# Two-block transformer kernel: first mixer's projection divided around transposes, gated rows turned bank by bank

## The edit

In the first mixer, the projection of u for tile 0 is divided: its pieces 0 to 3 run ahead of the last eight transposes of attention weights, the pieces 4 to 7 behind them. Later, the gated rows are turned into banks 2 and 7; TensorE now signals after each bank, VectorE copies a bank as soon as it is signalled, and the output projection of tile 0 takes pieces 4 and 5 (of both output halves) after the first copy and 6 and 7 after the second. A wait of the second block for the same semaphore counts one more.

```diff
--- before.py
+++ after.py
@@ -674,11 +674,13 @@
                                     start=i == 0, stop=True, skip_group_check=True)
             ins.then_inc(scores_done, 1)
 
-            def project_half(t, to, at):
-
-                for k in range(KD):
-                    ins = pe.matmul(bank[to][:, :], xT[:, k, t * P:(t + 1) * P], w_in[:, k, at:at + G1], start=k == 0, stop=k == KD - 1)
-                ins.then_inc(proj_done, 1)
+            def project_half(t, to, at, ks=range(KD)):
+
+                for k in ks:
+                    ins = pe.matmul(bank[to][:, :], xT[:, k, t * P:(t + 1) * P], w_in[:, k, at:at + G1], start=k == 0, stop=k == KD - 1,
+                                    skip_group_check=True)
+                if ks[-1] == KD - 1:
+                    ins.then_inc(proj_done, 1)
 
 
             pe.wait_ge(w_g_in, 16)
@@ -692,6 +694,8 @@
 
                     pe.wait_ge(neg_max, 2)
                 if j == 0:
+                    pe.wait_ge(w_u_wsT_in, 32)
+                    project_half(0, 0, W_QKV, range(0, 4))
                     pe.wait_ge(prob_ready, 2)
                     pe.wait_ge(ug_biased, 2)
                 for hh in range(NQ):
@@ -699,8 +703,7 @@
                     ins = pe.transpose(bank[t_bank[j][hh // 4]][:, (hh % 4) * P:(hh % 4 + 1) * P], src, ident)
                 ins.then_inc(pT_done, 1)
 
-            pe.wait_ge(w_u_wsT_in, 32)
-            project_half(0, 0, W_QKV)
+            project_half(0, 0, W_QKV, range(4, KD))
             pe.wait_ge(pT_ready, 3)
             for pair in range(NQ // 2):
                 kv = pair // 2 * HD
@@ -742,10 +745,13 @@
                 for t in range(TT):
                     ins = pe.transpose(bank[(2, 7)[c // 2]][:, (c % 2) * T + t * P:(c % 2) * T + (t + 1) * P],
                                        u_nat[:, t, c * P:(c + 1) * P], ident)
-            ins.then_inc(sguT_done, 1)
+                if c % 2:
+                    ins.then_inc(sguT_done, 1)
+            pe.wait_ge(sguT_ready, 1)
+            project_out(0, range(4, 6))
             pe.wait_ge(sguT_ready, 2)
-            for t in range(TT):
-                project_out(t, range(4, KD))
+            project_out(0, range(6, KD))
+            project_out(1, range(4, KD))
 
             def keep_warm(to, times):
 
@@ -1730,7 +1736,7 @@
                              quad(tt, 0)[half][:, 0:T].rearrange("p (i v) -> p i v", i=NP2)).then_inc(y2_ready, 1)
             y_deviation(1)
             tail_upper("out", 0)
-            act.wait_ge(sguT_done, 2)
+            act.wait_ge(sguT_done, 3)
             for b in range(2):
                 act.copy(ya_parts[0][:, 2 * b:2 * b + 2, :], bank[6 + b][:, :].rearrange("p (i t) -> p i t", i=2)).then_inc(sguT_ready, 1)
             for k in range(1, 4):
@@ -1904,8 +1910,8 @@
                 dve.wait_ge(bias_cast, n)
                 dve.scalar_tensor_tensor(out=bias_all[0:BIAS_ROWS, :], in0=bias_parts[0:BIAS_ROWS, :], scalar=const(f"drop{n}")[0:BIAS_ROWS, :],
                                          in1=bias_all[0:BIAS_ROWS, :], op0=ALU.mult, op1=ALU.add).then_inc(bias_less, 1)
-            dve.wait_ge(sguT_done, 1)
             for b in range(2):
+                dve.wait_ge(sguT_done, b + 1)
                 dve.tensor_copy(mixT[:, 4 + 2 * b:6 + 2 * b, :], bank[(2, 7)[b]][:, :].rearrange("p (k t) -> p k t", k=2)).then_inc(sguT_ready, 1)
 
             mix_bank = [[0, 1], [5, 6]]
```

## The program it belongs to

```python
def chunked_spatial_gating(u, g, ln_g, ln_b, w_s, b_s):
    ...
    u = jax.nn.gelu(u)
    g = jax.nn.gelu(g).reshape(B, S, N_GMLP_GROUPS, GMLP_GROUP_DIM)
    g = layer_norm(g, ln_g.reshape(N_GMLP_GROUPS, GMLP_GROUP_DIM), ln_b.reshape(N_GMLP_GROUPS, GMLP_GROUP_DIM))
    ...
    mixed = jnp.einsum('gts,bcsgd->bctgd', w, g) + b_s.T[None, None, :, :, None]
    return u * mixed.reshape(B, S, GMLP_WIDTH)

def token_mixer(x, w_in, b_in, sinks, ln_v_g, ln_v_b, w_spatial, b_spatial, w_out, b_out):
    proj = x @ w_in + b_in
    ...
    attn = sliding_window_attention(q, k, v, sinks)
    sgu = chunked_spatial_gating(u, g, ln_v_g, ln_v_b, w_spatial, b_spatial)
    return jnp.concatenate([attn, sgu], axis=-1) @ w_out + b_out
```

## The kernel as it stood

| | |
|---|---|
| median of 3 runs | 1477.11 us (1475.54 to 1477.27) |
| the profiled execution | 1473.65 us, span 1471.9 us |
| PE busy | 1393.5 us (95%) |
| DVE, ACT, POOL busy | 535.4, 341.7, 90.3 us |
| chain that ended last | PE 66%, DMA 28%, DVE 3%, ACT 2% |
| waits of PE at L841 for expert weights in ring | 23.4 us |
| HBM | 489.54 MB read, 333 GB/s over the span |

### Profiler output for the unedited kernel

How to read it: one execution, slowest core, us unless ns; L and a number is a source line. 1 busy time by engine, 2 the same in 40 slices (tenths; PEclk the granted TensorE clock), 3 DMA queues, 4 the chain that set the end, 5 groups by cost and what they waited for, 6 DMA issues and landing times.

```text
span 1471.9 us, 23690 instructions
## 1 busy us (share of the span) xinstructions
PE 1393.5 (95%) x10108; PEld 777.6 (53%) x10108; DVE 535.4 (36%) x980; ACT 341.7 (23%) x504; POOL 90.3 (6%) x44
## 2 busy tenths in 40 slices
PE   8999999999999999899889998998999999999998
PEld 6543333333333333333333333333979999899997
DVE  1763121111211211121112111212989658777767
ACT  0531011000100110010001000101766543444452
POOL 0000000000000000000000000002000050133232
PEclk9999999999999999999999999999999999999999
DMA  9699999999999999999999999999444123255552
GB/s 360 245 395 408 429 426 428 427 429 428 428 428 428 429 429 428 428 427 428 427 428 429 428 428 428 428 429 417 167 151 158 37 82 150 95 190 187 182 197 86
DMA packets 45125, 491.38 MB, mean 334 GB/s; under 512 B 5008, under 2 KB 5520, under 8 KB 13488
## 3 DMA queue, kind: packets, MB, share of 16 engines
q1 hardware_dynamic: 44928, 490.48, 81.2%
q10 hardware_dynamic: 144, 0.13, 0.0%
HBM read 489.54 MB, written 1.05 MB: 333 GB/s over the span
## 4 chain that ended last, share of the span: by engine, by line
PE 66%; DMA 28%; DVE 3%; ACT 2%; POOL 0%; issue 0%; SPq 0%; DVEq 0%; ACTq 0%
DMA ring<-in_w_exp 20%; PE bank L841 16%; PE bank L870 10%; PE bank L898 8%; PE bank L899 8%; PE bank L900 8%; DMA work<-in_w_exp 5%; DMA spare<-in_w_exp 3%; PE bank L800 3%; PE bank L788 2%; PE bank L729 2%; PE bank L650 1%; PE bank L680 1%; PE bank L808 1%; ACT spare L1487 1%; PE bank L861 1%
## 5 line engine op out<-in xcount | busy, mean ns | idle before, releaser
L841 PE MATMUL bank<-ring,spare 128*64 128x512 f32 x1344 | 302.2, 596 | 23.7 <-DMA ring<-in_w_exp 23.4
L2016 DVE TENSOR_SCALAR work<-bank 128x512 f32<-128x512 f32 x32 | 22.1, 691 | 740.5 <-PE bank L841 740.5
L841 PEld LDWEIGHTS bank<-ring,spare 128*64 128x64 f32 x1344 | 92.7, 136 | 219.8 <-issue 160.5
L870 PE MATMUL bank<-ring,spare 128*64 128x512 f32 x672 | 148.8, 595 | 14.7 <-ACT spare L1487 14.7
L899 PE MATMUL bank<-work_parts,ring_parts 128*128 128x256 f32 x568 | 158.1, 278 | 0.0
L1483 ACT ACTIVATE work<-work 128x512 f32<-128x512 f32 x32 | 20.2, 631 | 535.5 <-DVE work L2016 535.5
L841 PE MATMUL bank<-work,spare 128*64 128x512 f32 x576 | 129.7, 595 | 9.7 <-DMA work<-in_w_exp 9.7
L899 PEld LDWEIGHTS bank<-work_parts,ring_parts 128*128 128x128 f32 x568 | 107.0, 188 | 1.1
L870 PEld LDWEIGHTS bank<-ring,spare 128*64 128x64 f32 x672 | 46.9, 137 | 103.1 <-issue 90.3
L898 PE MATMUL bank<-hn_hi,ring_parts 128*128 128x256 f32 x352 | 98.1, 279 | 0.0
L900 PE MATMUL bank<-hn_hi,ring_parts 128*128 128x256 f32 x352 | 96.5, 274 | 0.0
(11 more groups left out here) (467 smaller groups left out, 1982.3 us busy)
## 6 DMA issues: line engine op xcount, KB each, us to landing
ring<-in_w_exp SPq DMA_DIRECT2D x126, 2048.0 KB, 34.6
work<-in_w_exp SPq DMA_DIRECT2D x54, 2048.0 KB, 34.9
spare<-in_w_exp SPq DMA_DIRECT2D x12, 2048.0 KB, 31.4
ring<-in_ffn_up SPq DMA_DIRECT2D x22, 1024.0 KB, 4.9
ring<-in_ffn_down SPq DMA_DIRECT2D x22, 512.0 KB, 3.5
ring<-in_w_in SPq DMA_DIRECT2D x2, 2048.0 KB, 17.2
ring<-in_w_out SPq DMA_DIRECT2D x4, 1024.0 KB, 16.7
ring<-in_w_k SPq DMA_DIRECT2D x4, 1024.0 KB, 16.5
```

The lines of the kernel that those rows point to most:

```text
L841: ins = pe.matmul(to[n2 * CAP:(n2 + 1) * CAP, :], x_e[:, 2 * j + kk, :], w[:, b, kk, n2 * BANK:(n2 + 1) * BANK], start=False, stop=j == UP ...
L870: ins = pe.matmul(y_bank[n2 * CAP:(n2 + 1) * CAP, :], hidT[:, k % 4, k // 4 * CAP:(k // 4 + 1) * CAP], w[:, kk, n2 * BANK:(n2 + 1) * BANK] ...
L2016: dve.tensor_scalar(gt, bank[4][:, :], LIMIT, None, ALU.min).then_inc(gt_ready, 1)
```

## Measured

The edit hardly moved the run time (-0.2%).

The changed kernel took 1473.98 us (median of 20 runs, 1472.93 to 1475.98), the kernel before 1477.14 us (20 runs, 1475.54 to 1478.45). The ratio is 0.998, 95% interval 0.9974 to 0.9986: 2.1 to 3.8 us less.

What follows compares the result with a forecast made beforehand. It took TensorE as the engine on the path ahead of the expert loop, and transfers as the loop's bound. About 1.6 and 1.05 us from two stops gave 2.6 us: 1477.1 - 2.6 = 1474.5 us, range 1473.0 to 1476.4.

Steps and rivals of the forecast that it cites:

- First stop: TensorE's 1.58 us idle before the last eight attention-weight transposes; filled by half the u projection, attention starts about 1.6 us earlier.
- That the transposes may come later because their copies stay hidden: Last attention-weight transposes come some 2 us later; their copies are out before the projection's second half is done.
- Second stop: TensorE's 1.38 us wait for copies of turned rows; earlier first copy and waiting for one copy save about 1.05 us.
- The later completion of the first output bank costs nothing: Token tile 0's first output bank completes 1.75 us later than it could; the second, as before, ends last.
- The loop keeps the gain: Expert loop, bound by transfers: loads and TensorE move forward together, so the whole 2.6 us should be kept.
- The forecast's way to a slower end: Expert loop's transfers lose half a per cent of their rate: 4.5 us, giving 1479 us; chance of over 0.2% slower 0.04.

Runs made afterwards that it cites:

- a second comparison: Both kernels run again, each unchanged: changed kernel 1472.85 us (10 runs), ratio to the kernel before 0.9985.

## Looking back

### Why the prediction was right, and where its terms were off

The prediction said 1474.5 us, 2.6 us below 1477.1, in a range of 1473.0 to 1476.4. The 20 runs gave 1473.98 against 1477.14 us, 3.16 us less (ratio 0.998, interval 0.9974 to 0.9986); a second comparison gave 2.63 us less (0.9985, 0.9976 to 0.9995). The chances were 0.59 for a change within 0.2% and 0.37 for faster by more. The medians of the 20 runs give 0.21%, those of the second comparison 0.18%, so the result stands on the line between the two.

**The main cause** is that TensorE, the engine on the path through the first mixer, lost two stops. From the second group of transposed attention weights to the first transposes of h it took 52.88 us before and 50.08 us after, 2.80 us less, in each of two profiles of each kernel. With the projection divided alone the stretch took 51.11 us (1.77 us less), with the copies bank by bank alone 51.85 us (1.03 us less); the two add up to the whole. With all of the new code but the old waits it took 52.88 us again, and the kernel's time did not differ from before (ratio 0.9999, 0.9989 to 1.0008).

**First stop, forecast 1.6 us: right in mechanism, too small in size.** The last eight transposes of attention weights waited for VectorE's bias add, and the profile showed 1.58 us of idle time before them; filling it with half of the u projection shortened the stretch by 1.77 us. Most of the difference lies in how the last product before a stop is drawn (the ends of products are modelled in the profile). The 16 transposes ahead of it show 1.91 us, but with work right behind them the next products start 1.75 us after their first (47.44 to 49.19): 0.16 us overlap with what follows, and a stop exposes them. The Trainium skill says the same in "TensorE: Matmul & The Clock Gate", section "Step-by-step: what each phase is for": the drain of one matmul overlaps the fill of the next, and an isolated one can't hide it. By its section "Single matmul latency" the constant part of the latency of one bf16 matmul at 2.4 GHz is 166 ns. The 0.16 us here are of that size, but the products are float32, and no run here shows that the two are the same thing. Of the remaining 0.03 us, 0.02 lie in the eight transposes, which reached the next products after 0.90 us behind the stop (50.54 to 51.44) and after 0.88 us without it (52.62 to 53.50); 0.01 us is rounding.

**That the transposes may come later because their copies stay hidden: right.** They began at 52.62 instead of 50.54 us, and ScalarE's copies still ended over 2 us ahead of attention. The limit was shown by putting the whole projection ahead of them: attention then waited 1.16 us for those copies, and the stretch was 1.23 us longer than with the projection divided.

**Second stop, forecast 1.05 us: right in size (1.03 us), wrong in one reason.** TensorE waited for VectorE's copies of two banks of turned rows. The forecast was 0.4 us for an earlier start of the first copy and 0.65 us for waiting for one copy instead of two. The rows give 0.43 and 0.60: the first copy starts 0.64 us after the transposes begin (82.30 to 82.94) instead of 1.07 (83.68 to 84.75), and the products start 0.74 us after it (to 83.68) instead of 1.34 (to 86.09). But the forecast let VectorE's last bias step, which ended at 83.91 in the old times, set the start of that copy. That step alone would have allowed a start 0.84 us earlier (84.75 - 83.91), so the 0.4 us do not follow from it. After the change VectorE was free at 82.53 us and waited 0.41 us for TensorE's first four transposes, until 82.94. It is these transposes that set the start, and half of the eight is 0.52 us of their 1.04. That the 0.4 us came so close is partly luck.

**The later completion of the first output bank costs nothing: right.** The new order of the output pieces completes that bank later. Its add came 5.46 us after the start of those products instead of 3.74, and the add to the second bank 7.68 us after, as before. With this order but the old waits the stretch was 52.88 us, as in the kernel before.

**The loop keeps the gain: right.** From the transposes of h to the last expert's scatter it took 923.07 us before and 923.26 us after, and 922.9 to 923.8 us over all eight profiles. The stretches count from the mixer's first row, which came 0.39 us later in the profile after (47.44 against 47.05). The first load of expert weights over those of the input projection was issued at 66.97 instead of 68.35 us, and the one that waits for both tiles of h at 102.57 instead of 104.98 (before, then after):

```profile
68.35 2.00 SPq L531 DMA_DIRECT2D ring<-in_w_exp  x4
...
104.98 0.33 SPq L531 DMA_DIRECT2D work<-in_w_exp  x1
```

```profile
66.97 2.02 SPq L531 DMA_DIRECT2D ring<-in_w_exp  x4
...
102.57 0.33 SPq L531 DMA_DIRECT2D work<-in_w_exp  x1
```

That is 1.38 and 2.41 us earlier, or 1.77 and 2.80 us with the 0.39 us of the later start: the loads moved forward by just what TensorE had gained by then. In the loop (100 to 1012 us) the transfer engines were busy throughout in both profiles, at 426 and 427 GB/s. The forecast's way to a slower end, 4.5 us lost to a lower transfer rate, did not happen.

**What the prediction did not see** lies outside the change. The first pair of profiles has the same span (1471.9 and 1472.1 us), though the medians differ by 3.16 us, because the feed-forward of the second block took 190.00 us in the one execution and 192.55 us in the other. The unchanged kernel before, profiled again, took 192.55 us there, so the slower pace does not need the change. That, and a start of the mixer's stretch that moved by up to 1.55 us, is as large as the gain. With one part of the change alone the medians were 2.55 us (the division) and 0.44 us (bank by bank) below the kernel before, where the stretches say 1.77 and 1.03. The kernel before spread over 7 us in those runs, which is much more than these differences; what made each of them was not traced.

### What to carry to other kernels

When an engine on the path waits for another, put in the gap work that depends on neither, and leave the rest of that work behind the delayed step, so that its own consumer's copies stay hidden too. The same copies can be handed over one bank at a time when the consumer can begin on a part, provided that the output which ends last is not made later. A gain of 0.2% is best read from the stretch that changed, between two instructions of one engine, since stages that nobody touched may differ by as much between two executions of the same code.

### What was not expected of the hardware

The feed-forward of the second block has two paces in executions at a granted clock of 1.0: its products on 256 columns took 274 to 279 ns on average in the faster one and 281 to 283 ns in the slower one, and the stage 190.0 us (two of eight profiles) or 192.3 to 192.6 us (six). The kernel before showed both. The difference is no single stop. Between its two profiles the lag of one ScalarE instruction that recurs in the stage (L1789) grew from 1.14 us at 1299 us to 3.30 us at 1449 us, by some 0.24 us in each 16.7 us. What sets the pace for an execution stays open; no run here took anything away that it might hang on.

The first stage is not fixed either: TensorE's first product began at 5.14 us in the first profile of the kernel before, 5.86 us in its second, and 4.89 us in the second of the changed kernel. By the second group of transposes the two profiles of before were 1.08 us apart (47.05 and 48.13).
